# One decoder step on one core: the eight sample rows projected in column groups, attention loads reordered, sample work in later output tiles

**Profiler page.** One profiled execution on the slowest core, in us unless ns is written; L12 is line 12 of the kernel. 1 busy time (PEld: TensorE's weight loads), 2 busy tenths in 40 slices (PEclk: granted clock), 3 DMA queues, 4 the chain that ended last, 5 costly groups with the idle time before them and its releaser, 6 DMA issues. The chain is left out here.

```text
span 3023.7 us, 47892 instructions
## 1 busy us (share of the span) xinstructions
PE 2781.7 (92%) x17669; PEld 1488.3 (49%) x17669; DVE 1986.0 (66%) x4070; ACT 836.7 (28%) x1768; POOL 376.2 (12%) x532
## 2 busy tenths in 40 slices
PE   8999999999999879997799959999999999999950
PEld 4555555555555468885454524444444444444420
DVE  5776677667776446666787647656566565665649
ACT  2222222222222136563533311221222212222122
POOL 1121112111121001532000000000000000000023
PEclk9999999999999979998899969999999999999985
DMA  8322332233222173755655528999999999999968
GB/s 303 128 81 88 129 101 80 80 125 112 82 80 80 27 194 108 224 168 177 220 179 178 225 94 343 413 408 410 416 408 414 411 412 410 413 411 411 407 242 353
DMA packets 192903, 721.51 MB, mean 239 GB/s; under 512 B 64792, under 2 KB 100648, under 8 KB 167216
## 3 DMA queue, kind: packets, MB, share of 16 engines
q1 hardware_dynamic: 161792, 609.70, 52.8%
q0 software_dynamic: 23568, 85.34, 8.4%
q10 hardware_dynamic: 7456, 25.37, 2.3%
HBM read 615.99 MB, written 171.47 MB: 260 GB/s over the span
## 5 line engine op out<-in xcount | busy, mean ns | idle before, releaser
L364 PE MATMUL z_ps<-w_in,xT 128*128 128x512 f32 x1904 | 838.4, 593 | 2.4 <-DMA w_in<-in_w_in_dram 2.4
L364 PEld LDWEIGHTS z_ps<-w_in,xT 128*128 128x128 f32 x1904 | 353.6, 191 | 403.8 <-issue 403.8
L1950 PE MATMUL a_ps<-w_gate,xT 128*64 128x512 f32 x1024 | 456.1, 598 | 3.4 <-DVE hidden L2050 2.8
L1950 PE MATMUL a_ps<-w_up,xT 128*64 128x512 f32 x1024 | 456.2, 599 | 0.0
L2034 DVE COPY hiddenT<-h_ps 128x384 f32<-128x384 f32 x64 | 35.7, 557 | 377.3 <-PE h_ps L1968 377.3
L1950 PEld LDWEIGHTS a_ps<-w_gate,xT 128*64 128x64 f32 x1024 | 135.7, 137 | 286.9 <-issue 285.9
L1325 PE MATMUL o_ps<-w_out,catT 128*128 128x512 f32 x544 | 249.6, 613 | 6.8 <-DVE catT L1696 5.9
L1978 PE MATMUL ya_ps<-w_down,hiddenT 128*64 128x512 f32 x1024 | 235.4, 602 | 1.3 <-ACT y L1907 1.3
L1959 PE MATMUL b_ps<-w_up,xT 128*32 128x256 f32 x2048 | 233.4, 381 | 0.0
L1959 PE MATMUL b_ps<-w_gate,xT 128*32 128x256 f32 x2048 | 233.4, 380 | 0.0
L2046 DVE RECIPROCAL sig_a<-sig_a 64x512 f32<-64x512 f32 x64 | 214.1, 3345 | 2.2
(11 more groups left out here) (356 smaller groups left out, 4093.5 us busy)
## 6 DMA issues: line engine op xcount, KB each, us to landing
w_gate<-in_w_expert_gate_dram SPq DMA_DIRECT2D x64, 2048.0 KB, 9.1
w_up<-in_w_expert_up_dram SPq DMA_DIRECT2D x64, 2048.0 KB, 15.2
w_down<-in_w_expert_down_dram SPq DMA_DIRECT2D x64, 2048.0 KB, 16.0
scratch_y_slots<-y ACTq DMA_DIRECT2D x64, 384.0 KB, 10.4
scratch_y_slots<-blank POOLq DMA_DIRECT2D x6, 2688.0 KB, 15.0
w_in<-in_w_in_dram SPq DMA_DIRECT2D x7, 2048.0 KB, 17.9
scratch_att<-att_rows SPq DMA_DIRECT2D x48, 264.0 KB, 2.2
parts<-scratch_att SPq DMA_DIRECT2D x16, 792.0 KB, 6.2
```

The costliest lines, as they stand in the source:

```text
L364: last = nc.tensor.matmul(z_ps[(u + g) % 2][:], xT[:, u, t, :], w_in[:, t, Z_COLUMN[g]:Z_COLUMN[g] + 512], start=(t == 0), stop=(t == KT - 1))
L1950: last = nc.tensor.matmul(a_ps[k * WIDE:(k + 1) * WIDE, :], xT[:, u, c, 0:WIDE], w[:, u, c, :], start=(c == 0), stop=(c == KT - 1))
```

**Starting point.**

| what | value |
| --- | --- |
| median of 3 runs | 3021.01 us (3020.92 to 3021.28) |
| profiled execution, its span | 3025.56 us, 3023.7 us |
| TensorE (PE) busy | 2781.7 us, 92% |
| VectorE (DVE) busy | 1986.0 us, 66% |
| ScalarE (ACT) busy | 836.7 us, 28% |
| 992.08 to 1054.86 us (sample pass) | PE busy 53.12 of 62.78 us, clock 0.96 |
| 1054.86 to 1130 us (attention starts) | PE busy 51.47 of 75.14 us, clock 0.72 |
| 1400 to 1494 us (output stage starts) | PE busy 62.80 of 94.00 us, clock 0.81 |
| 1760 to 2980 us (experts) | PE busy 1123.35 of 1220.00 us, clock 0.96 |

**Computes.**

```python
# for the prompt (2048 rows) and for the samples (8 rows, cached keys, values and state):
z = rmsnorm(x) @ w_in                                   # 1024 -> 3584: seven groups of 512 columns
hq, hk, hv, logf, zg, aq, ak, av = split(z)             # silu, forget gate, rotary
hg_o, state = hgrn2_recurrence(hq, hk, hv, logf, s0)    # S_t = diag(f_t) S_{t-1} + k_t v_t^T ; o_t = S_t^T q_t
att_o = merge([dilated_attention(aq, ak, av, w, d) for w, d in ((128, 1), (512, 4), (2048, 16))])
hn = per_head_rmsnorm(hg_o) * silu(zg)
x = x + concat(hn, att_o) @ w_out                       # 1024 -> 1024; four k-blocks from hn, four from att_o
x = x + moe(rmsnorm(x))                                 # 64 experts, top 2 of one group of 8
y = rmsnorm(x)
```

**Change tried.** Stage one: the 17th pass loses its full-width groups. The sample rows are loaded 16 times over, and each projection group multiplies 32 columns of the stationary tile into its own 32 partitions, four groups in one round and three in the next. The rest of the last prompt tile and the samples' elementwise work follow in a program of their own. Stage two: the loads of queries and keys come in six parts with one transfer each for q and k, the first four value tiles have a semaphore each, and the later parts are issued between the stores. Stage three: the recurrence's half of tile 0 is loaded and multiplied first, and pieces of the sample work move to later tiles.

```diff
+        ROUNDS = ((ZF, ZQ, ZG, ZK), (ZV, ZA, ZW))
...
-            body(TILES, 0, past=2, more=False)
...
+            sp.dma_start(x[:], A["x_sample"][:, 0, :].unsqueeze(0).broadcast_to([P // NS, NS, D])).then_inc(x_loaded, 16)
...
+            def sample_terms(r, terms):
+
+                for t in terms:
+                    for g in ROUNDS[r]:
+                        last = nc.tensor.matmul(z_ps[r][of_group(g), :], xT[:, 0, t, of_group(g)],
+                                                w_in[:, t, Z_COLUMN[g]:Z_COLUMN[g] + 512], start=(t == 0), stop=(t == KT - 1),
+                                                tile_position=(0, of_group(g).start))
+                if t == KT - 1:
+                    last.then_inc(z_done, 1)
+
+            j, v = TILES - 1, 1
+            pe.wait_ge(xT_ready, 2 * TILES + 2)
+            pe.wait_ge(av_ready, TILES)
+            sample_terms(0, range(KT))
+            product(j, 3)
+            pe.wait_ge(gate_ready, TILES)
+            sample_terms(1, range(KT // 2))
+            output(j, v, 2)
+            output(j, v, 3)
+            update(j, v)
+            sample_terms(1, range(KT // 2, KT))
+            pe.wait_ge(sample_q_ready, 1)
+            transposes(0, [sig_f[:, h * P:(h + 1) * P] for h in range(HGH)], f_turned)
+            pe.wait_ge(hn_ready, TILES)
+            transposes(2, [hn[:, h * P:(h + 1) * P] for h in range(HGH)], hn_turned)
...
-        QK_FROM = [0, P, 512, 1024, 1536, SEQ]
+        QK_FROM = [0, P, 2 * P, 512, 1024, 1536, SEQ]
...
             load_v(0)
             load_qk(1)
-            for x in range(1, 4):
-                load_v(x)
-            for b in range(2, 5):
-                load_qk(b)
-                for x in range(4 * b - 4, 4 * b):
-                    load_v(x)
+            load_v(1)
+            load_qk(2)
+            load_v(2)
+            load_v(3)
             for k in range(NU):
+                if k in (0, 2, 4):
+                    load_qk(3 + k // 2)
+                    for x in range(4 + 2 * k, 8 + 2 * k):
+                        load_v(x)
                 store(k)
...
+            load_cat(0)
             load_parts(0)
-            load_cat(0)
+            load_parts(1)
             load_input(0)
-            load_parts(1)
...
-                last.then_inc(o_done, 1)
+                terms(n, half, range(KT) if n else range(HGH, KT)).then_inc(o_done, 1)
...
+            pe.wait_ge(cat_in[0], 16)
+            for half in range(2):
+                terms(0, half, range(HGH))
             turn_att(0)
...
-                if n == 3:
+                if n == 5:
...
-                if n < 2:
+                if n in (1, 2):
                     act.wait_ge(cols_in, 16)
...
-                if n == 2:
+                if n in (3, 4):
+                    i = n - 3
                     dve.wait_ge(state_steps, 2)
...
-                if n in (0, 1, 3, 4, 5, 6):
-                    i = (0, 1, 3, 4, 5, 6).index(n)
+                if 1 <= n <= 6:
+                    i = n - 1
                     p, of = i // 2, slice(i % 2 * NS // 2, (i % 2 + 1) * NS // 2)
                     keys = ring[p // 2][:, of]
...
```

More of the change, by code:

```diff
@@ L156, in project_and_hgrn @@
         ones = sb("ones1", [P, 1])
+        cols = sb("cols1", [P, 3, HGH, NS])
         hn = sb("hn", [P, HGW])
@@ L194, in project_and_hgrn @@
                              "o_rstd_ready"))
+        sample_q_ready, sample_gate_ready, cols_ready = (sem(n + "1") for n in ("sample_q_ready", "sample_gate_ready", "cols_ready"))
         SPANS = 7
@@ L216, in turns, with of_group @@
         def turns(eng, body):
-            body(0, 0, past=0, more=True)
-            body(1, 1, past=1, more=True)
+            body(0, 0, past=0)
+            body(1, 1, past=1)
             with eng.Fori(0, (TILES - 2) // 2) as i:
                 for u in range(2):
-                    body(2 * i + 2 + u, u, past=2, more=True)
-            body(TILES, 0, past=2, more=False)
+                    body(2 * i + 2 + u, u, past=2)
+        ROUNDS = ((ZF, ZQ, ZG, ZK), (ZV, ZA, ZW))
+        def of_group(g):
+            i = [i for r in ROUNDS for i, x in enumerate(r) if x == g][0]
+            return slice(GROUP * i, GROUP * (i + 1))
         block = ctx.enter_context(nc.Block())
@@ L260, in store_tile, with copy_cache, body @@
                   .then_inc(akT_stored, 16)
-            def body(n, u, past, more):
+            def copy_cache(j, rows):
+                for name in ("k", "v"):
+                    src = A["cache_attn_" + name][0].rearrange("b w h e -> b w (h e)")
+                    sp.dma_start(A[f"new_{name}_sample"][:, bass.ds(j * P, rows), :], src[:, bass.ds(j * P + 1, rows), :])\
+                      .then_inc(cache_stored, 16)
+            def body(n, u, past):
                 if past:
@@ L266, in body @@
                     sp.wait_ge(squares_done, n)
[L267 to L270, removed]
+                sp.dma_start(x[:], A["x_prompt"][0, bass.ds(n * P, P), :]).then_inc(x_loaded, 16)
                 if past == 0:
@@ L278, in body @@
                 if past:
[L280 to L284, removed]
+                    copy_cache(n - 1, P)
                 if past == 2:
@@ L289, in _, with of_sample @@
             turns(sp, body)
-            store_tile(TILES - 1)
-            store_hgrn(TILES - 1)
+            sp.wait_ge(xT_filled, 2 * TILES)
+            sp.wait_ge(squares_done, TILES)
+            sp.dma_start(x[:], A["x_sample"][:, 0, :].unsqueeze(0).broadcast_to([P // NS, NS, D])).then_inc(x_loaded, 16)
+            copy_cache(TILES - 1, P - 1)
+            for j in range(TILES - 2, TILES):
+                store_tile(j)
+                store_hgrn(j)
             sp.wait_ge(state_ready, HGH * TILES)
             sp.dma_start(A["new_hgrn_prompt"].rearrange("h k v -> k h v"), state[:]).then_inc(state_stored, 16)
[L296 to L300, removed]
+            def of_sample(g):
+                return slice(of_group(g).start, of_group(g).start + NS)
+            sp.wait_ge(sample_gate_ready, 1)
             sp.wait_ge(av_ready, TILES + 1)
             sp.wait_ge(v_ready, TILES + 1)
+            for c, src in ((SG, q_nat[of_sample(ZG), :]), (SV, v_nat[of_sample(ZV), 0]), (SAV, av[of_sample(ZW), :])):
+                sp.dma_start(S["sample"][:, c * 512:(c + 1) * 512], src).then_inc(state_stored, 16)
+            sp.wait_ge(cols_ready, 3)
+            sp.dma_start(S["sample_cols"], cols[:]).then_inc(state_stored, 16)
             sp.wait_ge(rotated, 2 * TILES + 2)
-            sp.wait_ge(gate_ready, TILES + 1)
-            for c, src in ((SV, v_nat[0:NS, 0]), (SAQ, qk[0:NS, 0:ATW]), (SAK, qk[0:NS, ATW:]), (SAV, av[0:NS, :]),
-                           (SG, gate[0:NS, :])):
+            for c, src in ((SAQ, qk[of_sample(ZA), 0:ATW]), (SAK, qk[of_sample(ZK), ATW:])):
                 sp.dma_start(S["sample"][:, c * 512:(c + 1) * 512], src).then_inc(state_stored, 16)
-            sp.wait_ge(state_stored, 16 * 9)
+            sp.wait_ge(state_stored, 16 * 7)
             sp.wait_ge(cache_stored, 32 * TILES)
@@ L350, in output, with update, body @@
                                  start=False, stop=True).then_inc(o_done, 1)
-            def body(n, u, past, more):
+            def update(j, v):
+                pe.wait_ge(k_after_ready, j + 1)
+                pe.wait_ge(akT_ready, j + 1)
+                for h in range(HGH):
+                    last = nc.tensor.matmul(t_ps[1][:, h, :], k_after[:, h * HGD:(h + 1) * HGD],
+                                            v_nat[:, v, h * HGD:(h + 1) * HGD], start=True, stop=True)
+                last.then_inc(update_filled, 1)
+            def body(n, u, past):
                 j, v = n - 1, 1 - u
@@ L386, in body @@
                         transposes(2, [q_nat[:, h * P:(h + 1) * P] for h in range(HGH)], q_turned)
-                    if more and g == 3:
+                    if g == 3:
                         pe.wait_ge(qT_ready, n + 1)
@@ L395, in body @@
                     if g == 4:
[L396 to L399, removed]
+                        product(n, 0)
+                        pe.wait_ge(xT_ready, 2 * n + 3)
+                        transpose_x(1)
                         if past:
@@ L403, in body @@
                             transposes(0, [hn[:, h * P:(h + 1) * P] for h in range(HGH)], hn_turned)
-                    if more and g == 5:
+                    if g == 5:
                         product(n, 1)
@@ L414, in body @@
                         transposes(1, [qk[:, ATW + c * P:ATW + (c + 1) * P] for c in range(PAIRS)], ak_turned)
-                    if more and g == 6:
+                    if g == 6:
                         product(n, 2)
@@ L435, in guess, with output_squares, body @@
                 guess_rsqrt(nc, act, rsqrt_guess[:], mean_square[:], log_ready, n + 1, guess_ready)
-            def body(n, u, past, more):
+            def output_squares(n):
+                act.wait_ge(o_done, HGH * n)
```

(181 more changed lines are left out.)

6 lines of the change are left out of this document (2 added, 4 removed).

**Forecast.** TensorE was taken to bound the long stretches, with each microsecond saved before the experts reaching the end. Three seams summed as 3021 - 32 - 25 - 18 = 2946 us, range 2930 to 2970.

**Outcome.** Faster: a run takes 2.2% less time than it did.

The changed kernel takes 2953.32 us (median of 4 runs, 2948.99 to 2961.93) against 3021.15 us before: a ratio of 0.9776, 95% interval 0.9752 to 0.9799, 68 us faster. The profiled execution took 2961.93 us, its span is 2960.1 us. TensorE is busy 2747.5 us (93%), VectorE 1978.6 us.

The account below looks back on a forecast made before the run.

Parts of the forecast that it names:

- the samples' projection: Samples' own pass: seven groups, about 49 us, become about 14.5 us in column groups; gain 32 us after 3 us off.
- the third saving: Output stage: products moved into idle and the samples' keys read a tile later, less 4 us; gain 18 us.
- The end of the last prompt tile: Samples' pass: the last tile's output end, formerly hidden under later products, now shows; 3 us taken off the gain.
- the idle time ahead of attention: Attention's start: the first matmul's wait of 14.22 us, mostly barrier, stores and loads, was to stay.
- The second saving: Attention's start: loads in order of use free the first row store and VectorE, removing the 14.99 us wait; gain 25 us altogether.
- a smaller first load of keys: Attention's start: a smaller first key load gives 3 us more.
- half of tile 0's products: Output stage: these products move into the 14.42 us idle, worth 7 us or slightly more.
- The rest of the third saving: Output stage: samples' keys read a tile later remove the 12.98 us wait, about 15 us with the slower clock; 4 us back.
- The deduction of 4 us: Output stage: the state is done two tiles later and the third key load follows it, costing 4 us.
- The route by which the time would have risen: Column groups run one after another, last tile's chain adds 10 us, late key and value loads stop TensorE: 3030 us; slower 0.03.

**Why the prediction was nearly right, and where it was not.**

The prediction was 2946 us, from three savings: 32 us in the samples' projection, 25 at the start of attention and 18 at the start of the output stage. Measured were 2953.32 us, 68 us less than before. Against the one profile of the kernel before, the profiles in which a stretch ran the changed program show savings of 34 to 35 us in the projection (six profiles), 20 to 27 in attention (six) and 10 to 17 in the output stage (four). The direction, the places and two of the three sizes held; the third saving was overestimated, and one of its steps, priced at 7 us, brought nothing.

The largest cause is the samples' projection in column groups. Before, seven full-width groups took 7.03 us each, 49.2 us in all; now 112 records of 32 columns take 14.3 us, and attention starts 33.8 us earlier in the first profile. Four groups in rotation take 7.07 us where four full-width groups took 28.1 us, a factor of 3.98. The Trainium skill, "TensorEngine Tiling (Array Packing)", section "Theoretical Speedup", puts the gain of a small dimension of at most 32 at up to four times; this trace agrees, with 3.98. That most of the gain needs groups that are neighbours in the program was shown by issuing the same products group after group: they took 36.8 us, attention began 19.9 us later and the kernel took 2975.66 us. In that order the groups still overlap in part, so the fall from 49.2 to 36.8 us remained. The end of the last prompt tile, formerly hidden under later products, for which the prediction took off 3 us, shows as a wait of 2.22 us on `hn`; the idle time ahead of attention, which the prediction held fixed at 14.22 us, fell to 11.25 us, and no run shows why.

The second saving, at attention's start, was read rightly: a TensorE wait of 14.99 us that the profile books to `probsT` was VectorE held by the first row store, which SyncE issued only behind all loads, 43 us after the first product. Now the store leaves after 16 us and nobody waits for it. VectorE's own row before the change shows it, 17.18 us for that store, and with the loads issued first again the wait came back (15.09 us on VectorE, 12.90 us on TensorE, the products behind it at 3.68 instead of 2.00 us) and the kernel took 2969.26 us. The 3 us that the prediction gave to a smaller first load of keys showed as a second TensorE wait of 0.60 instead of 4.12 us. The size of the whole was 19.7 us in one profile of the changed kernel and 24.9 in another, against 25 predicted, and the difference is largely the clock: after a wait of 3.9 us further on, the granted clock over the next 50 us was 0.76 in the one and 0.90 in the other. A forecast of this stretch has to leave some microseconds for that.

The third saving failed in one step: half of tile 0's products, moved into the idle at the start of the output stage, were priced at 7 us and brought none. With them taken out, and the stage's loads in their old order, the kernel took 2954.46 us, beside 2954.62 for the changed kernel on the same chip, and the output stage was as short as in the shortest of four profiles with them (396.3 and 396.2 us). They did fill the idle; but the next thing TensorE needs, the normed rows of tile 0, hangs on VectorE's second add of tile 0, and VectorE's program has the merge of tile 2 ahead of it. In the first profile that merge waited 8.16 us for its rows, and TensorE 9.97 us for the normed rows. The load behind it took 16.6 us to land while 8 MB of the samples' loads were moving. With those loads held back it landed in 4.7 us and the normed rows came 7.9 us earlier, so this contention held them up. It wasn't to be had so: the keys were then late, VectorE stood 16.15 us for them at tile 1, and the kernel took 2962.51 us. No run held the loads back without the early products, so what these would bring without the contention isn't measured. An estimate is 5.6 us, from the normed rows at 37.6 us behind the last attention product with the loads held and at 43.2 us without early products, where the merge waited only 0.79 us. The Trainium skill, "DMA: Bandwidth & Descriptors", section "Issuing engines are not separate DMA queues", says that transfers run on the same 16 DMA engines and interleave, whichever engine issued them; SyncE's load, 16.6 us beside GpSimd's and 4.7 us ahead of them, agrees with it.

The rest of the third saving, the samples' pieces one or two tiles later, was put at 15 us less 4 for a later state, a net of 11 us. With the pieces put back the output stage took 413.55 us, against 396.2 to 402.9 with them moved, so they are worth 11 to 17 us, and by the median of its runs the kernel was 18 us slower. The deduction of 4 us didn't show in the first profile: VectorE's waits for sample keys in the whole output stage came to 1.6 us. What moves the stage between 396 and 403 us from run to run isn't settled; part of it is VectorE's wait for tile 2's rows, 4.9 to 8.2 us.

The route by which the time would have risen, groups running one after another plus late keys and values, didn't happen.

**What to carry to other kernels.**

Here eight rows through 512 columns of a weight matrix cost 7.03 us, as much as a full tile of 128 rows; if several column blocks share their rows, give each block its own column group and rotate through the groups in the program, term by term. Issue stores in the order in which their buffers are needed again, not behind loads for later: a wait booked to a neighbouring engine may be a store stuck in the issuing program. Before work is moved into idle time, look for what the next step hangs on; if that is another load, the idle only moves, and large loads started early elsewhere can be the reason, as the 16.6 against 4.7 us of one load showed here.

**What was not expected of the hardware.**

Groups issued one after another still overlap in part: 24 records in three groups took 7.11 us where 0.44 us each (7.03 us for 16 records) would give 10.6 us, and 2 us in mid-stretch showed 12 records against 5 at the start of the longer round. Which products ran beside which isn't settled by these runs. And the same wait of 3.9 us in mid-attention left the clock at 0.76, 0.83, 0.90, 0.93 and 0.93 of full speed over the next 50 us in five profiles, with TensorE busy throughout and the same program up to there: it stood at half for some 24 us in the first case and some 7 us in the last two. No run shows what decides it.
